# Matmuls on zeros between the last five gathers of each layer, behind the last value product and behind the transposes

### What does this kernel compute?

```python
def peer_layer(h, w_q, sub_keys, expert_u, expert_v):
    q = (h @ w_q).reshape(T, PEER_HEADS, 2, PEER_HALF)
    s = einsum('thcd,chnd->thcn', q, sub_keys)
    ...                                            # top 16 of the pair sums -> idx, softmax -> gate
    act = gelu(einsum('thkd,td->thk', expert_u[idx], h))
    return einsum('thk,thkd->td', gate * act, expert_v[idx])

for layer in range(2):
    h = rms_norm(x, mix_norm[layer])
    x = x + (parallel_gmlp_mla(h, ...) if layer == 0 else conformer_conv(h, ...))
    h = rms_norm(x, ffn_norm[layer])
    x = x + peer_layer(h, ...)
```

### What was edited?

Matmuls of a 128x128 block of ones with 256 columns of zeros (fp32), into a PSUM bank that nothing reads at that time, are added in four kinds of place: in the last step of each layer, one each ahead of the value products of gathers 11, 12 and 13 and two ahead of that of gather 14; one behind the last value product; and, in layer 0 alone, one behind the transposes. They wait for nothing themselves and signal nothing.

```diff
+WARM_AT_END = {11: 1, 12: 1, 13: 1, 14: 2}
...
                     if nxt:
                         broadcast(*nxt)
+                    if step == STEPS[layer] - 1 and m in WARM_AT_END:
+                        keep_warm(pe, WARM_AT_END[m], 1)
                     value(n, step == 0 and m == 0, nxt is None)
+            keep_warm(pe, 1, 1)
 
             pe.wait_ge(S("y_out"), layer + 1)
             for c in range(D * slots // P // P):
                 a = pe.transpose(bank[2][:, c * P:(c + 1) * P], y_tok[:, c * P:(c + 1) * P], ident[:, :])
             a.then_inc(S("y_turned"), 1)
+            if layer == 0:
+                keep_warm(pe, 1, 1)
```

### Where does the old version spend its time?

The page is one execution under the profiler, slowest core; times in us unless marked ns, Lnnn a source line. Parts: engine busy times, 40 slices in busy tenths (PEclk is TensorE's granted clock), DMA queues, the critical chain, the costliest instruction groups (busy, mean ns, idle before and its releaser), DMA issues.

```text
span 482.2 us, 4908 instructions; the slowest of 8 cores (467.3 to 482.2 us)
## 1 busy us (share of the span) xinstructions
PE 342.5 (71%) x1669; PEld 116.6 (24%) x1669; DVE 243.2 (50%) x606; ACT 135.6 (28%) x356; POOL 125.8 (26%) x184
## 2 busy tenths in 40 slices
PE   4999978856974487648767775696883472866664
PEld 3443433533110111111111111254641211111110
DVE  3613472677543854394535334349617268643343
ACT  3132561573221322123211111233232433311111
POOL 3203000052442133313432220037401541432300
PEclk8899999979789688756977679589586556665555
DMA  7999977989999999999999999699681899999993
GB/s 198 323 337 331 330 241 226 313 288 311 345 343 310 340 344 332 304 345 334 334 301 351 334 336 304 226 303 348 261 304 46 296 306 334 349 338 342 338 351 147
DMA packets 27018, 146.40 MB, mean 304 GB/s; under 512 B 3184, under 2 KB 3312, under 8 KB 14704
## 3 DMA queue, kind: packets, MB, share of 16 engines
q0 software_dynamic: 13600, 98.57, 61.0%
q1 hardware_dynamic: 13392, 47.50, 30.2%
HBM read 145.93 MB, written 0.13 MB: 303 GB/s over the span
## 4 chain that ended last, share of the span: by engine, by line
DMA 34%; PE 33%; DVE 19%; ACT 7%; issue 4%; POOL 1%; SPq 0%; DVEq 0%; POOLq 0%; ACTq 0%
DMA sb_arena<-uv,sb_idx 32%; PE wide L498 8%; PE bank L602 8%; DVE sb_junk L1153 5%; PE wide L593 3%; PE bank L655 2%; DVE sb_arena L344 2%; DMA sb_ring<-w_in 2%; PE bank L657 1%; PE bank L672 1%; DVE sb_arena L1362 1%; ACT sb_wv L919 1%; PE wide L672 1%; PE bank L476 1%; PE wide L676 1%
## 5 line engine op out<-in xcount | busy, mean ns | idle before, releaser
L1153 DVE SCALAR_TENSOR_TENSOR sb_junk<-wide,sb_arena 128x1024 bf16<-128x1024 f32 x96 | 117.5, 1224 | 135.5 <-DMA sb_arena<-uv,sb_idx 98.6
L602 PE MATMUL bank<-sb_arena,sb_wv 128*64 128x512 f32 (+1 forms) x512 | 122.0, 689 | 69.7 <-ACT sb_wv L919 68.8
L455 POOL DMA_INDIRECT sb_arena<-uv,sb_idx x96 | 93.0, 969 | 253.5 <-PE bank L602 164.0
L593 PE MATMUL wide<-sb_stack,sb_sel 96*128 96x512 bf16 x192 | 77.7, 498 | 6.4 <-issue 6.4
L914 ACT ACTIVATE sb_acts<-sb_dots 128x1 f32<-128x1 f32 x96 | 19.5, 203 | 187.0 <-DVE sb_junk L1153 186.7
L602 PEld LDWEIGHTS bank<-sb_arena,sb_wv 128*64 128x64 f32 (+1 forms) x512 | 21.6, 149 | 135.8 <-ACT sb_wv L919 131.4
L498 PE MATMUL wide<-sb_ring,sb_h_win 128*64 128x256 f32 (+1 forms) x384 | 43.7, 433 | 5.1 <-DVE sb_h_win L1050 2.7
L593 PEld LDWEIGHTS wide<-sb_stack,sb_sel 96*128 96x128 bf16 x192 | 12.5, 106 | 92.9 <-issue 77.7
L919 ACT ACTIVATE sb_wv<-sb_gate_w,sb_acts 128x64 f32<-128x64 f32 (+1 forms) x96 | 32.6, 340 | 3.2
L498 PEld LDWEIGHTS wide<-sb_ring,sb_h_win 128*64 128x64 f32 (+1 forms) x384 | 23.3, 143 | 19.9 <-issue 4.6
L574 PE MATMUL bank<-sb_consts,sb_scratch 128*128 128x16 f32 x12 | 3.3, 355 | 29.4 <-DVE sb_scratch L1134 29.4
(11 more groups left out here) (238 smaller groups left out, 356.1 us busy)
## 6 DMA issues: line engine op xcount, KB each, us to landing
sb_ring<-w_q SPq DMA_DIRECT2D x32, 512.0 KB, 10.3
sb_ring<-pw SPq DMA_DIRECT2D x24, 512.0 KB, 10.8
sb_ring<-w_in SPq DMA_DIRECT2D x8, 512.0 KB, 19.4
sb_ring<-w_out SPq DMA_DIRECT2D x8, 512.0 KB, 19.9
sb_ring<-w_in SPq DMA_DIRECT2D x8, 336.0 KB, 9.7
sb_keys<-keys SPq DMA_DIRECT2D x2, 1024.0 KB, 16.6
sb_arena<-uv,sb_idx POOLq DMA_INDIRECT x96, 19.4
sb_arena<-xT SPq DMA_DIRECT2D x2, 640.0 KB, 7.4
```

What stands on the lines that cost most here:

```text
L455: pool.indirect_dma_start(uv[n % UV][0:r, :], None, t[f"uv{layer}"], bass.IndirectOffsetOnAxis(ap=idx[0:r, sg, q:q + 1], axis=0)).then_inc ...
L593: a = pe.matmul(wide[n % 2][:, cols], sel[layer][:, col * P:(col + 1) * P], stack[which][:, cols], start=True, stop=True)
L602: a = pe.matmul(bank[0][tile * slots:(tile + 1) * slots, 0:width], wv[:, n % WV, 0:slots], uv[n % UV][:, D + width * tile:D + width * (til ...
L1153: dve.scalar_tensor_tensor(out=junk[:, :], in0=wide[n % 2][:, :], scalar=1.0, in1=uv[n % UV][:, 0:D], op0=ALU.mult, op1=ALU.mult, accum_ou ...
```

### How fast was the old version?

| | |
|---|---|
| time, median of 3 runs | 478.96 us (478.62 to 479.51) |
| the profiled execution, slowest core (core 3) | 482.2 us |
| cores 0, 1, 2, 3 | 474.2, 468.7, 477.4, 482.2 us |
| cores 4, 5, 6, 7 | 476.2, 467.3, 480.8, 476.7 us |
| TensorE matmuls busy, core 3 | 342.5 us (71%), mean granted clock 0.761 |
| DMA engines, core 3 | mean 304 GB/s |
| granted clock, core 3, 296:300, 300:304, 304:308, 308:312, 312:316 us | 0.94, 0.50, 0.50, 0.50, 0.50 |
| the same stretches, core 6 | 1.00, 1.00, 0.76, 0.81, 1.00 |
| the same stretches, core 0 | 1.00, 1.00, 0.59, 0.98, 1.00 |
| granted clock, core 3, 427 to 482 us | 0.50 |
| TensorE matmuls busy, core 3, 452.0 to 476.9 us | 15.93 of 24.90 us |
| last gather's wait in the chain, layer 0 and layer 1 | ends at 303.24 and 475.08 us |

### What happened to the run time?

The kernel needs nearly the same time, 0.47% less.

The kernel after took 479.36 us (median of 20 runs, 475.41 to 486.15), against 481.72 us for the kernel before in runs of the same comparison; the ratio of the two is 0.9953, with a 95% interval of 0.9932 to 0.9975. Applied to the 478.96 us of before it is 476.7 us, or 2.3 us less (1.2 to 3.3). The kernel became faster by 0.47%.

The account below looks back on a forecast made before the run. The prediction took both gather stages as DMA-bound, with a serial tail behind each layer's last gather. About 1 us from layer 0 plus layer 1's possible gain were summed to about 1.5 us: 477.5 us, range 474.8 to 479.8.

Parts of the forecast that it names:

- the clock sets this tail and that the added work keeps it high: Tail behind layer 0's last gather: if the clock stays high, core 3 saves about 4 us in transposes, projection and value products.
- What one added matmul costs: Each added matmul on TensorE: about 0.5 us at the high clock (four in 2.05 us), roughly 0.9 us at the low one.
- How it is kept high: The change makes TensorE busier in gaps of 0.9 to 1.5 us for each gather, so the clock may stay high.
- about 1 us of the 4 us comes through: Layer 0's tail: core 6 was only 1.4 us shorter with a fast tail, so about 1 us of core 3's saving reaches the kernel.
- layer 1 gives 0.5 us and more on every core: Layer 1's end: a risen clock takes 0.5 us from the value product and 0.3 us from the transposes, on every core.
- The way to the other side: Clock stays low, matmul behind the last value product delays both layers' transposes by 0.2 to 0.5 us: 480.2 us; slower 0.12.
- The sum, 1.5 us: Whole kernel: the gains of layer 0's tail and layer 1's end together, about 1.5 us, for a forecast of 477.5 us.

### Why was the prediction partly right?

The main cause of the outcome (ratio 0.9953, 0.9932 to 0.9975, about 2.3 us of 479 us) is TensorE's clock in the serial stretch behind layer 0's last gather. With the added matmuls the time from the last dot product to the row sums of the next projection (layer 0's tail) fell from 10.30 to 7.44 us in the mean of the eight cores, and the following 66 us up to layer 1's first dot product did not change (66.1 and 66.3 us). With the matmuls in layer 0 alone that time was 7.65 us and the kernel's ratio 0.9964 (0.9923 to 1.0006); with them in layer 1 alone it was 10.14 us and the ratio 0.9992 (0.9965 to 1.0019). Each tail is from one profiled execution; three kernels with the same work in layer 0 had 7.44, 7.65 and 7.90 us, so a mean over eight cores differs by some tenths from one execution to the next.

Point by point:

- That the clock sets this tail and that the added work keeps it high: right. On core 3 the prediction wanted about 4 us; the core's tail went from 11.30 to 7.15 us, 4.15 us less, with the transposes at 0.65 instead of 1.12 us and the projection's first part at 3.24 instead of 5.68 us. The Trainium skill, page "TensorE: Matmul & The Clock Gate", Part 1, puts it so: "the default state is throttled, and activity releases the throttle". The runs agree: with added matmuls of 16 columns the clock in layer 1's last gathers stayed at 0.50 on all eight cores, with 256 columns it rose on all eight in the kernel after, and on seven with the matmuls in layer 1 alone.
- What one added matmul costs: about 0.5 us at the high clock, read from four records in 2.05 us. The reading was wrong, and the figure right by luck. An fp32 matmul leaves two records and the clock in that stretch was 0.50, so the row shows two matmuls at 1.03 us each at the low clock, where the prediction put 0.9 us. Measured in the kernel after, two matmuls take 1.03 us at the high clock, and one takes 1.06 us at the low clock, 1.22 us behind the last value product.
- How it is kept high: the prediction named only the gaps between the gathers. That was not enough. With those five matmuls alone the tail was 9.19 us in the mean and still 10.78 to 11.12 us on four cores; with only the two behind the last value product and the transposes it was 8.28 us, and the projection's matmuls ran at the high clock on all eight cores. Over the profiles of all kernels but the one with 16 columns, the last value products were fast (2.44 to 2.46 us from the last dot product to the transposes) on 16 of 32 cores with the first kind in layer 0 and on 2 of 24 without it; the projection reached its row sums in 3.07 or 3.08 us on 31 of 32 cores with the second kind and on 8 of 24 without it. The second kind works even where the clock has already fallen: with it alone the last value products were still slow on seven cores, and the projection was fast on all of them. Together they give 7.44 us.
- That about 1 us of the 4 us comes through, because the second slowest core was only 1.4 us shorter and already had a fast tail: too small, the first of two mis-sized terms. It took one execution's order of the cores for the kernel's. In the profile before, six of eight cores had a clock that was low in this tail for at least part of the projection, and which ones were spared changes between executions: with layer 0 untouched, in the kernel with the matmuls in layer 1 alone, the short tails (7.15 and 8.05 us) were on cores 6 and 5, in the profile before (8.26 and 8.31 us) on cores 0 and 6. In 33 timed runs of the kernel before, each of the eight cores was the slowest at least once, core 3 in 9 of them. So what counts is nearer the mean gain of a core: 2.86 us of tail, 2.3 us (1.2 to 3.3) in time. That the one follows from the other is argued and not tested, but the other kernels fit: with only the two matmuls behind, the mean tail was 2.0 us shorter and the time 1.9 us (0.5 to 3.3).
- That layer 1 gives 0.5 us and more on every core: the second mis-sized term, and the mechanism was only half right. The clock does rise. But before the last value product TensorE waits again for up to 2.4 us, and on some cores the clock has fallen by then. Where it stays high, the tail is 5.2 us instead of 5.9; where it falls, the warming matmul behind the last value product takes 1.22 us at the low clock, longer than ScalarE's copy (0.38 us), and the tail is up to 6.3 us. In the mean it was 5.96 us against 5.89 before. Without that one matmul no core was above 5.91 us and the mean was 5.45 us.
- The way to the other side (a low clock, with the matmul behind the last value product delaying the transposes by 0.2 to 0.5 us): it happened, as a part of the outcome. It cost about 0.4 us in layer 1 on the cores whose clock had fallen; in layer 0 it was more than paid back by the projection.
- The sum, 1.5 us, was below the measured 2.3 us: layer 0's term was less than half of what it gave, layer 1's was 0.5 us or more too high, and the two errors partly cancelled. That the time came out near the forecast is in part luck.

What stays open: whether small matmuls of 16 columns help in layer 0 at all (9.23 us in the mean against 10.30, with cores from 7.15 to 11.70 us); how much the five matmuls between the gathers add by themselves (9.19 us in one execution, ratio 1.0018, 0.9967 to 1.0069); and how much of the 0.5 us between 5.96 and 5.45 us in layer 1 is chance.

### What carries over to other kernels?

Filling TensorE's waits with work on zeros paid here where a serial stretch of TensorE followed a long wait and set the end; the fill that counted most was the one in the short hand-overs right ahead of the long block of matmuls, since it could raise a clock that had fallen. Put none where it outlasts the hand-over that it fills and little work follows to gain it back (1.22 us for 256 fp32 columns at the low clock, beside a copy of 0.38 us, ahead of transposes of 0.69 us). And with cores whose clocks differ from one execution to the next, size a gain by the mean over all cores, not by the order of the cores in one profile.

### What did the runs show of the hardware?

- The same kernel, with the same work in layer 0, had tails of 8.3 us on two cores and of 9.7 to 11.3 us on six: the clock falls at different points on the cores of one execution.
- The fall can come inside an idle time or behind it. On core 6 of the kernel after, TensorE had been idle since 466.9 us when the clock fell at 469.0 us, 0.2 us before the last value product. On core 5 of the kernel with matmuls only between layer 0's gathers, the clock stayed high through an idle time of 2.28 us and a product of 1.08 us and was low for the next product, 0.29 us later. The granted clock of the two cores, core 6 first:

```profile
468.50:469.00 0.50, 0.00 (x0) 0.00 (x0) 0.06 (x2) 0.37 (x2) 0.00 (x0) 0.96 0.00 0
469.00:469.20 0.20, 0.00 (x0) 0.00 (x0) 0.00 (x0) 0.15 (x1) 0.00 (x0) 0.50 0.00 0
...
298.50:299.80 1.30, 1.03 (x4) 0.20 (x4) 0.96 (x2) 0.48 (x3) 0.00 (x0) 1.00 0.99 375
300.10:302.20 2.10, 1.97 (x4) 0.29 (x4) 0.00 (x0) 0.05 (x1) 0.00 (x0) 0.50 0.89 353
```

The Trainium skill, "TensorE: Matmul & The Clock Gate", "HAM oscillation", describes waits for a DMA between bursts of matmuls after which each burst starts cold. Core 6 agrees; on core 5 the low clock was first seen one product later.

- A matmul of 128 by 16 columns in fp32 took 0.45 us at the low clock and 0.29 us at the high one, against 1.06 and 0.60 us for 256 columns. A sixteenth of the columns took about half of the time, and it did not raise the clock in layer 1.
